# Hybrid DeltaNet and differential attention layer on eight cores: four of sixteen normed x tiles made on GpSimd, a third buffer for them, one gather per group, output products in pieces, and a new order of every queue

### Which function is being tuned?

```python
def hybrid_layer(x, ...):                      # x (1, 2048, 1024) float32
    h = rmsnorm(x, norm_w)
    proj = h @ w_in                            # 1024 x 4104
    # group A, 4 heads of 128: gated DeltaNet, chunks of 64
    qkv = silu(causal_depthwise_conv(concat([gq, gk, gv]), conv_w))
    beta = sigmoid(gb); g = -exp(a_log) * softplus(ga + dt_bias)
    # per chunk: t_inv = inverse(I + strict(k_beta @ k.T * decay)); u = t_inv @ v_beta; w = t_inv @ k_dec
    # scan over chunks: v_new = u - w @ S; o = q_dec @ S + a_qk @ v_new; S = S * exp(gl) + k_dec.T @ v_new
    o_a = rmsnorm(o_a, gdn_norm_w) * silu(gz)
    # group B, 4 heads: p = softmax(q1 k1 + alibi) - lam * softmax(q2 k2 + alibi), causal; o_b = p @ v
    o_b = rmsnorm(o_b, diff_norm_w) * (1 - lam_init) * silu(dz)
    return x + concat([o_a, o_b]) @ w_out
# then a final rmsnorm
```

### What was edited?

`xa` of tiles 3, 6, 9 and 12 moves from VectorE, where it was one instruction, to GpSimd, where it is two (a scaling by the row's factor, a product with the norm weights). Normed x has three buffers instead of two; the third lies in `A32`, the tile of the substitution, which is idle in that stage. The gather into `A32` is one DMA that repeats its source four times, instead of four DMAs. The output products `oa` of eighteen matmuls are issued in three pieces of six. The steps of all five queues stand in a new order; the number of matmuls is the same. In the diff the queues are cut to the stretches that are spoken of.

```diff
-PIECES = {"conv": 8, "dk": 8, "dv": 8, "z": 4, "q": 4, "dq": 4}
+PIECES = {"conv": 8, "dk": 8, "dv": 8, "z": 4, "q": 4, "dq": 4, "oa": 3}
+X_POOL = (3, 6, 9, 12)
...
 TEXT = {
     "tensor": """
-        xb conv xb ba xb dv conv xb dv conv dv conv xb*2 ba*3 dv conv xb ba conv*4 xb*2 ba*2 conv*3 dv xb*2 ba*2
-        dv*4 xb ba xb ba dv*3 xb ba xb dv ba xb ba*2 dv ba dv*6 conv*2 gate conv gate conv*5 dv*7 gram dv kq*4 gram
-        tv kq*4 conv*36 tv gram conv*4 kq*8 conv*3 tv gram conv kq*6 tv kq*10 y kq*2 z2 kq*2 z0*2 sc y z0 sc tk z2
-        z0 y sc*2 s2 z2 s3 z1*4 s1 conv*2 s2 conv*6 y gq oq z2 s3 conv*3 s1 conv pt*2 s2 conv*3 s3 pt*2 conv s1 conv
...
-        conv*2 s2 conv s3 pv s1 z0 sc s2 tk z2 s3 z0 sc z0 s1 gq z0 s2 oq s3 ot*2 s1 sc s2 sc s3 o*2 s1 ot*2 s2 s3 o
-        pt*2 o pt s1 pt s2 s3 pv s1 ot s2 s3 o*2 ot o*2
+        xb*2 conv xb ba dv conv*2 dv xb dv xb conv xb dv conv*3 xb conv*2 xb conv*3 xb kq*2 xb kq*2 ba*6 xb*2 ba*3
+        kq xb ba*2 xb*2 kq xb kq*2 dv ba*4 dv*7 conv gate conv gate conv*6 dv*8 gram dv*8 tv gram kq*8 conv*29 tv
+        conv*11 kq*11 gram kq*5 conv tv conv*2 gram conv z0*4 tv kq*4 y oq gq z2 sc*2 y z1*2 tk z2 sc s2 y s3 sc z2
+        s1 z1*2 s2 conv*6 s3 conv s1 conv*2 s2 conv*2 s3 conv*4 s1 conv pt conv s2 pt conv*3 s3 pt conv*3 pt conv s1
+        conv*14 gram conv*5 tv pv y sc z2 tk conv sc s2 conv*2 s3 sc s1 conv gram s2 conv s3 sc conv*2 s1 conv*5 s2
...
+        dv*2 y s3 dv*2 s1 dv s2 dv*7 pt*2 s3 dv*5 pt*2 dv s1 dv s2 dv*6 s3 ot*2 s1 z0 z2 s2 tk pv s3 z0 sc s1 z0 sc
+        z0 s2 sc s3 sc o*4 s1 o*2 s2 ot*2 s3 s1 o s2 pt*2 s3 o pt s1 pt s2 o*2 s3 o*2 s1 pv s2 ot s3 o*2 ot o*2
     """,
...
     "gpsimd": """
-        xq*16 gbm*2 e2 gram gbm*2 gram sub*3 gram sub gram expand*2 sub*4 z0 z1 oq gbm*2 pv gram expand gbm gram sub
...
+        xq*4 xa xq*3 xa xq*3 xa xq*3 xa xq*3 gbm*2 e2 gbm gram gbm gram sub*4 gram*2 expand*2 z0 oq sub*3 z1 sub gbm
...
-        xn = vb[:, :, :].rearrange("p i n -> p (i n)").rearrange("p (u n) -> p u n", u=2)
+        vb_flat = vb[:, :, :].rearrange("p i n -> p (i n)")
+        xn = [vb_flat[:, 0:D], vb_flat[:, D:2 * D], A32[:, :, :].rearrange("p i j -> p (i j)")]
...
+        def normed(i):
+
+            if i in X_POOL:
+                return x_np, X_POOL.index(i) + 1
+            return x_n, i + 1 - sum(p < i for p in X_POOL)
+
...
-                    wait(sp, x_n, i - 3)
+                    sp.wait_ge(*normed(i - 4))
...
-                    for s in range(SPLIT):
-                        dst = A32[first + s:first + GC * NB * SPLIT:SPLIT, :, :].rearrange("q i j -> q (i j)")
-                        sp.dma_start(dst, src).then_inc(a32_in[g // GH], 16)
+                    src = src[:, None, :].to_broadcast([GC * NB, SPLIT, BB * BB])
+                    dst = A32[first:first + GC * NB * SPLIT, :, :].rearrange("q i j -> q (i j)")
+                    sp.dma_start(dst, src).then_inc(a32_in[g // GH], 16)
...
-                    for n, (k, oo, ww) in enumerate(terms):
+                    each = len(terms) // pieces
+                    for n, (k, oo, ww) in list(enumerate(terms))[each * piece:each * (piece + 1)]:
                         mm = pe.matmul(dst[:], oo[:, k, u * P:(u + 1) * P], ww[:, k, half * BLK:(half + 1) * BLK],
                                        start=n == 0, stop=n == len(terms) - 1)
-                    mm.then_inc(done, 1)
+                    if piece == pieces - 1:
+                        mm.then_inc(done, 1)
...
-                    if i >= 2:
-                        dve.wait_ge(*turn_bank(("xb", i - 2, 1))[1:])
-                    dve.scalar_tensor_tensor(out=xn[:, i % 2, :], in0=xs[:, i % 4, :], scalar=row_rec[:, i % 4:i % 4 + 1],
+                    if i >= 3:
+                        dve.wait_ge(*turn_bank(("xb", i - 3, 1))[1:])
+                    dve.scalar_tensor_tensor(out=xn[i % 3], in0=xs[:, i % 4, :], scalar=row_rec[:, i % 4:i % 4 + 1],
...
+                elif kind == "xa":
+                    (i,) = a
+                    n = X_POOL.index(i) + 1
+                    pool.wait_ge(x_r, i + 1)
+                    if i >= 3:
+                        pool.wait_ge(*turn_bank(("xb", i - 3, 1))[1:])
+                    if n == 1:
+                        pool.wait_ge(nw_set, 2)
+                    pool.tensor_scalar(xn[i % 3], xs[:, i % 4, :], row_rec[:, i % 4:i % 4 + 1], None, ALU.mult)\
+                        .then_inc(x_scaled, 1)
+                    pool.wait_ge(x_scaled, n)
+                    pool.tensor_tensor(xn[i % 3], xn[i % 3], nwrow, ALU.mult).then_inc(x_np, 1)
```

More of the change, by code:

```diff
@@ L128, in streams @@
         "gate": [(kind,) for kind in gate],
-        "xq": steps("xq", range(4, NT) if on == "SP" else tiles), "xa": steps("xa", tiles), "xb": steps("xb", tiles),
+        "xq": steps("xq", range(4, NT) if on == "SP" else tiles), "xa": steps("xa", [i for i in tiles if (i in X_POOL) == (on == "POOL")]), "xb": steps("xb", tiles),
         "ba": steps("ba", tiles),
@@ L144, in streams @@
         "on": steps("on", own) + steps("obn", own), "ot": steps("ota", own, range(2)) + steps("otb", own),
-        "o": steps("oa", own, range(2)) + steps("ob", own, range(2)),
+        "o": (steps("oa", own, range(2), range(PIECES["oa"])) if on == "PE" else steps("oa", own, range(2)))
+             + steps("ob", own, range(2)),
     } | {kind: steps(kind, heads_) for kind in ("oq", "e2", "gq")} | {
@@ L169 @@
[L169 to L173, removed]
@@ new lines @@
+        conv*11 kq*11 gram kq*5 conv tv conv*2 gram conv z0*4 tv kq*4 y oq gq z2 sc*2 y z1*2 tk z2 sc s2 y s3 sc z2
+        s1 z1*2 s2 conv*6 s3 conv s1 conv*2 s2 conv*2 s3 conv*4 s1 conv pt conv s2 pt conv*3 s3 pt conv*3 pt conv s1
+        conv*14 gram conv*5 tv pv y sc z2 tk conv sc s2 conv*2 s3 sc s1 conv gram s2 conv s3 sc conv*2 s1 conv*5 s2
+        conv kq*4 conv*6 s3 conv pt s1 pt conv s2 kq tv pt s3 kq y kq*2 s1 kq*5 z2 kq*12 pt y kq*2 pv kq*3 z2 tk y
+        s2 kq*2 s3 z2 kq s1 kq*2 s2 kq conv s3 gram s1 conv sc conv s2 conv s3 z1*2 s1 z1*2 s2 y tv sc z2 s3 y tk s1
@@ new lines @@
+        sc s2 z2 s3 sc y s1 z0*2 z2 s2 gram s3 z0*2 dv*2 s1 dv*22 z1*4 dv*5 s2 dv*3 s3 conv s1 conv s2 conv tv s2
+        conv s3 conv*3 tk conv pt s3 pt conv s1 y conv*3 z2 conv y s2 conv tk gram s3 z2 conv*6 s1 conv*2 s2 conv*4
+        s3 conv*2 s1 conv*2 s2 conv tv y conv s3 conv s1 gram conv s2 conv*2 s3 conv*2 s1 conv*2 s2 conv*2 s3 conv
+        s1 gq pt*2 s2 conv*2 s3 pv s1 conv sc s2 conv tv sc conv z2 sc*2 y kq*2 tk kq*2 conv*8 z2 conv*8 pt*2 kq*2
+        pt*2 kq*3 s3 pv s1 oq kq*2 y kq s2 gram kq s3 kq*3 s1 kq*3 s2 kq*3 s3 kq*3 z2 s1 kq*2 s2 kq s3 kq*2 s1 y kq
@@ new lines @@
+        s2 kq tv s3 tk z2 s1 y sc s2 z2 sc gram s3 sc kq*2 s1 kq*2 s2 conv*2 s3 sc conv s1 conv z0 y s2 z0*2 s3 tk
+        s1 z0 z2 s2 conv tv conv*3 s2 conv*3 y conv z2 conv*2 y pt*2 z2 conv tk conv pt conv*5 pt conv*8 s3 conv*3
+        s3 conv*2 s1 conv*2 s2 conv*2 s3 conv s1 gram s2 conv*3 s3 conv*2 gram s1 dv*4 gq s2 dv s3 dv y s1 tv z2 dv
+        s2 y dv s3 tk z2 dv*8 s1 dv*3 s2 dv s3 dv*2 s1 dv s2 dv s3 dv s1 gram s2 dv s3 dv*3 y s1 dv z2 s2 dv*2 y s3
+        conv s1 z2 tk oq s2 conv*2 s3 conv s1 conv*2 s2 conv*5 s3 conv*2 s1 conv*2 s2 conv s3 z1*4 s1 conv*2 y s2
@@ new lines @@
+        conv*2 s3 gram s1 z2 conv*3 s2 conv y s3 tv*2 s1 z2 s2 pv s3 tk sc s1 conv sc s2 conv tv s2 sc conv*2 sc s3
+        kq s3 y kq*4 s1 kq*3 s2 kq*2 s3 z2 kq s1 kq y kq s2 kq*3 gq tk z2 pt s3 pt kq s1 kq*2 s2 kq*2 s3 kq*2 s1
+        kq*8 s2 kq s3 pt*2 s1 kq*3 pv s2 y sc z2 s3 sc y kq sc s1 tk z2 oq dv sc s2 dv s3 dv s1 dv s2 dv*2 y dv z2
+        dv*2 y s3 dv*2 s1 dv s2 dv*7 pt*2 s3 dv*5 pt*2 dv s1 dv s2 dv*6 s3 ot*2 s1 z0 z2 s2 tk pv s3 z0 sc s1 z0 sc
+        z0 s2 sc s3 sc o*4 s1 o*2 s2 ot*2 s3 s1 o s2 pt*2 s3 o pt s1 pt s2 o*2 s3 o*2 s1 pv s2 ot s3 o*2 ot o*2
@@ L199 @@
[L199 to L202, removed]
+        xq w xq xb xq w xb xq xb w xq w xq xb xq xb xq conv xb xq dv xq xb*2 convb xq conv xq*2 xb*2 xq convb xq*2
@@ new lines @@
+        xb*6 kq gate*2 dv gate*4 conv convb gbm*2 e2 dv gbm*2 dv tv kq conv convb conv convb conv convb tv conv w
+        convb conv w convb kq w kq tv conv w tv z0 convb kq y oq w full y tk s2 y w ex z1 ex s2 full prg*3 conv w s2
+        prg convb conv pt w pt s2 pt convb pt conv convb conv gbm convb conv tv convb pv y tk s2 gbm s2 conv ex*2
+        conv convb w s2 kq prg*4 pt*2 w s2 conv pt tv y convb kq full convb kq pt y pv kq tk y s2 full gbm s2 kq s2
+        conv w y s2 tv z1 y tk s2 full w y ex s2 ex gbm w z0 gbm s1 prg*4 dv w dv w dv z1 s2 dv w s3 s1 s2 tv s2
@@ new lines @@
+        convb s3 tk pt conv pt y convb full y s2 tk e2 conv gbm convb s2 conv convb s2 tv conv y s2 convb conv s2
+        pt*2 s2 convb pv s2 tv conv full y ex tk kq ex convb prg conv w prg*3 conv pt*2 w pt*2 w oq gbm convb y kq
+        s2 pv w convb s2 kq full s2 kq y s2 tv tk y s2 gbm full kq s2 w s1 conv ex s2 y w tk ex s2 z0 tv prg convb
```

(84 more changed lines are left out.)

42 lines of the change are left out of this document (removed).

### What did one profiled run look like?

How to read it: one execution, slowest core, us unless ns; L and a number is a source line. 1 busy time by engine, 2 the same in 40 slices (tenths; PEclk the granted TensorE clock), 3 DMA queues, 4 the chain that set the end, 5 groups by cost and what they waited for, 6 DMA issues and landing times.

```text
span 678.4 us, 16198 instructions; the slowest of 8 cores (669.1 to 678.4 us)
## 1 busy us (share of the span) xinstructions
PE 634.0 (93%) x5977; PEld 442.4 (65%) x5977; DVE 464.9 (69%) x1156; ACT 326.4 (48%) x759; POOL 303.3 (45%) x697
## 2 busy tenths in 40 slices
PE   5988999979899989899999999999999999998894
PEld 3968645546656547779566567797666575897561
DVE  4999747737979833666676684676668765567754
ACT  4875533236537324384334644545436453564531
POOL 1331238838722861488028621763168557201111
PEclk9999989979999989899999999999999999999997
DMA  8754310133421111432200323202110332234001
GB/s 245 242 166 122 72 41 29 41 80 80 94 71 21 35 43 36 103 87 53 54 22 16 75 84 78 73 16 59 34 38 5 82 115 48 48 99 144 25 16 77
DMA packets 43710, 48.69 MB, mean 72 GB/s; under 512 B 29361, under 2 KB 32497, under 8 KB 43506
## 3 DMA queue, kind: packets, MB, share of 16 engines
q1 hardware_dynamic: 43200, 47.54, 26.2%
q10 hardware_dynamic: 434, 0.13, 0.1%
HBM read 43.69 MB, written 3.96 MB: 70 GB/s over the span
## 4 chain that ended last, share of the span: by engine, by line
PE 43%; DVE 14%; POOL 13%; DMA 8%; issue 7%; ACT 5%; SPq 2%; POOLq 0%; ACTq 0%; DVEq 0%
PE bank L812 25%; POOL prod L1808 6%; POOL U L1811 5%; PE bank L1082 3%; DMA wst<-in_w 3%; DMA Cv<-in_w_out 2%; PE bank L1026 2%; ACT SC L1089 2%; PE bank L1009 2%; DVE xTl L1457 2%; PE bank L1000 2%; PE bank L1038 2%; DVE Cv L1512 1%; PE bank L984 1%; DMA a_scr<-A 1%
## 5 line engine op out<-in xcount | busy, mean ns | idle before, releaser
L812 PE MATMUL bank<-xTh,W 128*128 128x512 f16 (+3 forms) x944 | 280.3, 360 | 2.9 <-DVE xTl L1457 2.3
L812 PE MATMUL bank<-xTl,W 128*128 128x512 f16 (+3 forms) x472 | 168.5, 359 | 0.0
L812 PEld LDWEIGHTS bank<-xTh,W 128*128 128x128 f16 x944 | 93.0, 100 | 84.9 <-issue 7.1
L812 PE MATMUL bank<-W,xTh 128*128 128x128 f16 x1280 | 115.2, 220 | 0.2 <-DVE xTl L1457 0.2
L812 PE MATMUL bank<-W,xTl 128*128 128x128 f16 x640 | 111.3, 220 | 0.0
L1808 POOL TENSOR_TENSOR prod<-A,U 128x60 f32<-128x60 f32 (+24 forms) x248 | 97.4, 393 | 18.9
L812 PEld LDWEIGHTS bank<-W,xTh 128*128 128x128 f16 x1280 | 100.3, 98 | 4.3 <-issue 1.5
L1811 POOL TENSOR_TENSOR U<-U,prod 128x60 f32<-128x60 f32 (+24 forms) x248 | 92.2, 372 | 19.4
L812 PEld LDWEIGHTS bank<-xTl,W 128*128 128x128 f16 x472 | 47.0, 100 | 31.2 <-issue 1.4
L812 PEld LDWEIGHTS bank<-W,xTl 128*128 128x128 f16 x640 | 62.9, 98 | 0.0
L1357 DVE SCALAR_TENSOR_TENSOR W<-wst,W 128x512 f16<-128x512 f32 x60 | 44.6, 769 | 16.4 <-ACT W L1089 16.4
(11 more groups left out here) (218 smaller groups left out, 1191.4 us busy)
## 6 DMA issues: line engine op xcount, KB each, us to landing
wst<-in_w SPq DMA_DIRECT2D x30, 512.0 KB, 3.9
SC<-in_x SPq DMA_DIRECT2D x16, 512.0 KB, 5.0
A<-g_scr SPq DMA_DIRECT2D x16, 256.0 KB, 4.4
A<-a_scr SPq DMA_DIRECT2D x64, 64.0 KB, 2.5
wst<-in_w_out SPq DMA_DIRECT2D x4, 512.0 KB, 4.0
Cv<-in_w_out SPq DMA_DIRECT2D x4, 512.0 KB, 4.4
keys<-in_c_keys SPq DMA_DIRECT2D x1, 1024.0 KB, 7.5
a_scr<-A SPq DMA_DIRECT2D x64, 16.0 KB, 1.6
```

The lines of the kernel that those rows point to most:

```text
L812: mm = pe.matmul(dst, lhs, rhs, start=start, stop=stop)
```

### What were the times without the change?

| | |
|---|---|
| median of 3 runs | 679.03 us (677.71 to 680.63) |
| profiled execution's own time | 680.04 us |
| span of its slowest core (core 1) | 678.4 us (cores: 669.1 to 678.4) |
| mean granted clock, cores 0 to 3 and 4 to 7 | 0.979 and 0.988 |
| busy: TensorE, weight load | 634.0 us, 442.4 us |
| busy: VectorE, ScalarE, GpSimd | 464.9 us, 326.4 us, 303.3 us |
| DMA moved | 48.69 MB, 43,710 packets |

### What happened to the run time?

New time over old: 1.0134, so slower.

The changed kernel takes 688.74 us (median of 4 runs, 685.82 to 708.26), against 679.83 us for the kernel before on the same chip (median of 4). The ratio is 1.0134, with a 95% interval of 1.0093 to 1.0174; the other executions took 685.82, 687.25 and 690.22 us, against 677.71, 679.03 and 680.63 us. In the profiled execution (690.22 us) the cores span 679.8 to 688.4 us; before they spanned 669.1 to 678.4 us.

A forecast was written before the change was run, and what follows sets the result against it. The prediction took TensorE to bound the kernel, busy 634.0 of 678.4 us, so only its idle time and clock could give. Sum: 679 - 3 - 4.8 - 1.5 - 1 + 2.3 = 671 us, range 662 to 680 us.

The forecast's parts named there:

- GpSimd has the room: x stage, 20 to 60 us: GpSimd, 15.2 us busy, can take the four scalings, 2.9 us a pass, 23 us in all.
- 3 us less idling of TensorE: x stage: four scalings leave VectorE, freeing 5.1 us there; with the third buffer TensorE idles 3 us less.
- 1.5 us of clock: Stretch of head 0's TU wait: granted clock 0.83 loses 3.4 us in 20; 1.5 us expected back.
- All 4.8 us of the wait for TU go: Head 0: eight more projection pieces ahead of the first y step remove the whole 4.8 us wait.
- The tail's 1 us: Tail: o products in pieces of six fill gaps of the last recurrence, 3.3 us idle; 1 us gained.
- The heads' loss of 2.3 us: Heads 1 to 3: the new order opens other waits; 2.3 us added, against 7.0 us of Rt waits.
- The way to the other side: Late GpSimd tiles starve TensorE in the x stage (four times about 1.5 us), Rt waits double: 684 us; slower's chance 0.13.

### Why was the prediction wrong?

It forecast 671 us (662 to 680) and faster; measured were 688.74 us, 1.3% slower. The main cause is where four of the sixteen row scalings of the x stage run (the stage that scales each tile of x by its rows' inverse roots, transposes and splits it). With them alone put back on VectorE the changed kernel took 680.22 us, 1.0028 times the kernel before (1.0001 to 1.0055); with them alone moved to GpSimd, in the old orders, it took 692.17 us, a ratio of 1.0201. A part of that is a low clock of two cores, but the other six spanned 677.6 to 684.6 us in the profiled execution, where the eight of the kernel before had spanned 669.1 to 678.4.

**"GpSimd has the room" was the step that failed.** The prediction compared 23 us of new work with the idle time of GpSimd between 20 and 60 us, said that the next tile's root would wait behind each scaling, gave that no price, and counted 3 us less idling of TensorE. By its own numbers, 15.2 and 23 us, GpSimd would be busy 38.2 of 40 us, which leaves no room for anything that comes late; it was busy 37.5. The two passes were priced at 2.9 us each, and they took 3.0 and 2.4 us on the mean. Every root and every scaling of GpSimd's then stood in one line without a gap: from 24 to 62 us it waited for 0.0 to 0.8 us on the eight cores (14.2 to 18.4 us before, from 24 us to the last root), three roots and a scaling took 11.7 us where three roots had come every 8.6 us, and the last root was ready at 62.3 us instead of 54.9 (core 3). A tile scaled on VectorE was ready 1.3 us after its root where VectorE was free, one scaled on GpSimd 5.3 us after, and TensorE transposes the tiles in order. VectorE waited for roots, 6.2 us from 20 to 80 us instead of 1.3 (core 3), and TensorE for both engines' tiles. Its idle time from 20 to 80 us rose from 4.2 to 10.1 us (mean of the cores), instead of falling by 3, and the x stage ended 8.0 us later.

Load and lateness both count, and their shares in this kernel stay open. With the next tile's root ahead of each scaling, the same work with more gaps and a start 4.5 us later for tile 3, the idle time became 15.9 us and the kernel was 5.3% slower than the one before: lateness costs without more load. With one pass instead of two, which takes off both load and lateness, it was 3.8 us.

The Trainium skill, "GPSIMD Engine Reference", section 4.1 "Engine selection", gives elementwise work to VectorE and calls GpSimd about two times slower for operations of two inputs. The trace agrees for that case: 2.37 us on GpSimd for the product of two tiles of 128x1024 against 1.28 us on VectorE, which does the scaling in the same instruction. The same line calls operations of one input roughly line-rate. The trace does not: the scaling of 128x1024 by a factor per row took 2.86 us, longer than the product of two tiles, and the measurement decides.

**The clock was left out.** The granted clock came down with the idle time in the x stage. Before it was 1.00 from 20 to 80 us, with TensorE busy 18 to 19 of each 20 us (cores 1 and 3). Changed, TensorE was busy 14.3 us between 40 and 60, and the clock was 0.83 there and 0.83 from 60 to 80. From 20 to 100 us the low clock comes to 6.7 us of full speed, against 1.4 before. So 5.9 us more idle time came together with 5.3 us more low clock. Some of this doesn't come through, since the x stage's end moved by 8.0 us and not by 11. The sum of the idle time alone doesn't tell the clock: with one pass instead of two TensorE idled 3.8 us in all, less than before, but nearly all of it between 40 and 60 us (busy 15.6 to 17.4 of 20 us), and the low clock was 4.8 us. The prediction had counted 1.5 us of clock as a gain.

**"All 4.8 us of the wait for TU go" was wrong by its count and by its start.** TU is the result of the substitution on GpSimd, and TensorE's step y waits for it. The 4.8 us were those of one core; the mean over the cores was 6.6 us, and 5.7 us in the changed kernel. The prediction counted eight more pieces of projection before the first y step, from the start of the kernel on. But the substitution can't start before the second gram step, which makes what it works on, and from there to y the new list has 76 pieces and the old one 72: the other four, of kq, stand ahead of that gram step and delay the substitution as well. Three counts and three waits go together: 72 pieces and 6.6 us before, 76 pieces and 4.6 us with the scalings back on VectorE, and 80 pieces and 1.4 us with the old start in front of the new order. In the changed kernel the x stage held up the start besides: the substitution began at 108.4 us instead of 100.2 (means of the cores). And TU came 12.8 us behind the last step of the substitution where it had come 8.7 us behind; it was 11.5 and 12.3 us in the two kernels just named. In the list of the DMA-issuing engine a weight load now stands between the store of the substitution's result and its fetch back (`tput gdump wl tget` for `tput gdump tget`), in all three of these kernels, which may be the reason; taking it out alone was not tried.

**The tail's 1 us became a loss of 3.** From the last update of the state to the end it was 21.6 us before and 24.4 after (means of the cores; 22.6 and 24.7 on core 3), and 24.5 in the kernel with the scalings back on VectorE. Two of the new pieces of output products, twelve matmuls of 0.22 us, now stand between that update and the steps that need it. The pieces fill gaps where they are and lengthen the chain where there is no gap. That they are the whole loss was not tested alone.

**The heads' loss of 2.3 us did not come.** From the end of the x stage to the last state update it was 1.4 us less than before, and 4.4 us less with the scalings back on VectorE (means of the cores, one execution each). The waits for Rt, VectorE's step in each round of the recurrence, fell from 4.6 to 1.8 us; the 7.0 us that the prediction had gone by were the largest of the eight cores. With the old start and the new order behind it the kernel took 678.53 us, a ratio of 1.0001 (0.9969 to 1.0034): gain and loss cancel in the time.

The way to the other side that the prediction named, four tiles that each starve TensorE for 1.5 us, came near for the x stage's idle time: 1.4 us a tile with four, 1.3 with two. It had a chance of 0.13, paired with a doubling of the waits for Rt that didn't happen, and without the clock; that its 684 us lie nearer to the measured time is in part luck.

### What carries over to other kernels?

Work moved to a partly idle engine is paid twice where other engines take the results in order. Add up the round that the engine then has to walk through, the steps that others wait for included (11.7 us for three tiles here), and compare it with the pace of the stage (8.6 us). And compare the time from input ready to output ready on both engines with the slack of the buffers. An idle time of some us in a stretch where TensorE was nearly always busy should be priced with the clock that may fall with it. When a reordering is to hide a wait, count the work between the event that starts the waited-for chain and the wait, not from the kernel's start, and follow whether that event itself moves. And read a wait on all cores before pricing it: one core's wait for TU seemed to grow from 4.8 to 7.4 us on another core, while the mean fell from 6.6 to 5.7.

### What did the runs show of the hardware?

The spacing of TensorE's matmuls shows its clock. Output products of the changed kernel, core 3, in order of time, first at the high and then at the low level (2.4 and 1.2 GHz):

```profile
671.65 0.38 PE L1098 MATMUL bank<-xTl,xTh 128*128 128x512 f16 x1
671.87 0.38 PE L1098 MATMUL bank<-xTh,xTl 128*128 128x512 f16 x1
...
677.15 0.63 PE L1098 MATMUL bank<-xTl,xTh 128*128 128x512 f16 x1
677.58 0.63 PE L1098 MATMUL bank<-xTh,xTl 128*128 128x512 f16 x1
```

From start to start it is 0.22 us and 0.43 us. The Trainium skill, "TensorE: Matmul & The Clock Gate", section "Wait — 56ns, not 53.3ns?", has 215.7 and 426.7 ns for 512 columns, and the trace agrees. In the long stretch at a granted clock of 0.81 to 0.84 it is neither: 0.26 us, here on core 1 of the kernel with two tiles on GpSimd.

```profile
641.43 0.43 PE L1098 MATMUL bank<-xTh,xTl 128*128 128x512 f16 x1
641.69 0.44 PE L1098 MATMUL bank<-xTh 128*128 128x512 f16 x1
```

On GpSimd a small step can be held for as long as a long instruction of VectorE. The first step of an inverse root, one element per partition, took 0.19 us at best and 1.28 us again and again in the x stage, and its mean rose from 349 ns before to 682 ns after (core 3). Each of the six that took 1.28 or 1.29 us between 24 and 62 us on core 3 of the changed kernel began 0.05 us after a scaling on VectorE and ended with it:

```profile
47.21 1.28 DVE L1466 SCALAR_TENSOR_TENSOR vb<-SC,sm,kd 128x1024 f32<-128x1024 f32 x1 [0.73 <-POOL sm L1788]
47.26 1.28 POOL L1786 TENSOR_SCALAR sm<-sm 128x1 f32<-128x1 f32 x1
```

A root that queues on GpSimd starts just when its forerunner sets off VectorE's next scaling, so queued roots cost more than roots that come one by one. VectorE's scaling, 1.28 us as a rule, took 3.36 us once, at 40.4 us of the kernel whose GpSimd made the next tile's root ahead of each scaling, while GpSimd was in its own passes (36.8 to 42.7 us). That the two engines hold each other up is argued from these times, and was not tested alone.

The long stretch at a clock of about 0.8 from 620 us on came on four cores (0, 1, 6, 7) in two of the profiled kernels, on two and on six cores in two others, and on none in the kernel before or the changed one. With the four scalings alone on GpSimd in the old orders cores 6 and 7 had such a stretch from 80 to 140 us and beyond (0.81, TensorE busy 20 of 20 us), while cores 4 and 5 stood at 1.00 from 100 to 140 us. In the two-tile kernel TensorE was busy 19 to 20 of 20 us in it. It made some 10 us of low clock more on these cores than on the others of the same run. What starts it stays open.
